# A quarter of the experts' tokens by gathered rows, dense products for the rest, and other products among PE's in attention and recurrence

### What does this kernel compute?

```python
xn = rmsnorm(h, norm1_g); z = xn @ w_in            # 1544 + 1824 + 2048 columns
y_fox  = fox_attention(fq, fk, fv, log_f)          # 8 heads of 64, causal, with decay
y_rwkv = rwkv7_time_mix(z_rwkv, ...)               # state scan over 528 steps, 8 heads
mixed  = sigmoid(z_gate[:, :D]) * (y_fox @ w_branch_fox) + sigmoid(z_gate[:, D:]) * (y_rwkv @ w_branch_rwkv)
h = (h + mixed @ w_out)[N_META:]
x_c = rmsnorm(h, norm2_g)
q = x_c @ w_q                                      # 8 heads x 256
t1, i1 = top_k(q[..., :128] @ sub_k1.T, 16); t2, i2 = top_k(q[..., 128:] @ sub_k2.T, 16)
top_s, pos = top_k(t1[..., :, None] + t2[..., None, :], 16)   # of 256 sums
ids = (i1 * 128 + i2)[pos]; gate = softmax(top_s)
hid = gelu(einsum('chkd,cd->chk', u[ids], x_c))
h = h + einsum('chk,chkd->cd', gate * hid, v[ids])
```

### Which lines change?

Tokens 0 to 383 keep the dense products, which become 384 columns wide (hidden layer), and 3 row tiles (last stage). For the last 128 tokens the picked rows of `u` and `v` are fetched by indirect DMA, 128 rows (one per token) at a time, 128 fetches from each table, and DVE makes dot products with the rows of `u` and adds the weighted rows of `v`. DVE takes over POOL's low parts; POOL issues the fetches. The last stage sums all 128 chunks in PSUM instead of adding groups of 4 on DVE. The top-k of sums has 88 candidates instead of 256. The projection has 27 tiles; the 16 gate tiles move into attention (10) and the recurrence's inputs (6), the attention branch into the recurrence. The preparation of attention moves into the projection, its mask product goes from float32 to bfloat16, and the hardware loops are unrolled.

```diff
+ND = 3
+TD = ND * P
+UPH = 12
+USLOT = 5
+GSLOT = 2
+NRC = PH * UPH + 2
+NCAND = 88
+GBUF_R = 8
+GBUF_E = 6
+ROWS_FROM = 2
 
...
+        "zG", "xh", "xl", "wh", "wl", "z_done", "w_lo", "gate_out"))
+    X = slice(N_META, T)
+
+    def product(pe, p):
+        g, k, s = p // KD, p % KD, (NFIRST + p // KD) % 3
+        if k == 0:
+            pe.wait_ge(w_lo, NFIRST + g + 1)
+            if g >= 2:
+                pe.wait_ge(gate_out, g - 1)
+        mm = matmul3(nc, g_ps[:, g % 2], (wh[:, s, k], wl[:, s, k]), (xh[:, k, X], xl[:, k, X]), k == 0, k == KD - 1)
+        if k == KD - 1:
+            mm.then_inc(z_done, 1)
+
...
+            score(0)
+            score(1)
+            for u in range(NU):
+                gate_product(pe, GATE_AT[u][0])
+                turn(u)
+                if u + 2 < NU:
+                    score(u + 2)
+                for p in GATE_AT[u][1:]:
+                    gate_product(pe, p)
+                values(u)
...
+            def fox_product(c, slot):
+                p = fox_piece(c, slot)
+                if p is None:
+                    return
+                m, k = p // PIECES, p % PIECES
+                if p == 0:
+                    pe.wait_ge(wb_in, 16)
+                if p % PIECES == 0 and m >= 1:
+                    pe.wait_ge(fox_out, m)
+                mm = nc.tensor.matmul(ps[:, FOX], wbf[:, k, m * P:m * P + P], yfT[:, k],
+                                      start=(k == 0), stop=(k == NP4 - 1))
+                if p % PIECES == PIECES - 1:
+                    mm.then_inc(fox_done, 1)
...
-    def split_lo(pool, m, s):
-        pool.wait_ge(u_hi, m + 1)
-        nc.gpsimd.tensor_tensor(ul[:, s], uraw[:, s], uh[:, s].bitcast(F32), ALU.subtract).then_inc(u_lo, 1)
...
+    def split_lo(dve, m):
+        dve.wait_ge(u_hi, m + 1)
+        nc.vector.tensor_tensor(ul[ring_slot(m)], uraw[ring_slot(m)], uh[ring_slot(m)].bitcast(F32),
+                                ALU.subtract).then_inc(u_lo, 1)
+
+    def product(pe, m, ks=range(KD)):
+
+        high, low = uh[ring_slot(m)], ul[ring_slot(m)]
         if ks[0] == 0:
             pe.wait_ge(u_lo, m + 1)
-            if isn(m, 2):
+            if m >= 2:
                 pe.wait_ge(hid_out, m - 1)
         for k in ks:
-            mm = matmul3(nc, h_ps[:, s], (uh[:, s, k], ul[:, s, k]), (x2h[:, k], x2l[:, k]), k == 0, k == KD - 1)
+            mm = matmul3(nc, h_ps[:, m % 2, 0:TD], (high[:, k], low[:, k]), (x2h[:, k, 0:TD], x2l[:, k, 0:TD]),
+                         k == 0, k == KD - 1)
...
         def _(pool):
+            for j in range((PH - 1) * TOPK):
+                pool.wait_ge(row_listed, j // TOPK + 1)
+                if j >= GBUF_R:
+                    pool.wait_ge(rows_eaten, j - GBUF_R + 1)
+                nc.gpsimd.indirect_dma_start(
+                    urows[:, j % GBUF_R], None, d["u_rows"],
+                    bass.IndirectOffsetOnAxis(ap=gidx[:, j:j + 1], axis=0)).then_inc(row_in[j % GBUF_R], 16)
+
...
+            def dot(h, k):
+
+                if h == 0:
+                    return
+                j = (h - 1) * TOPK + k
+                dve.wait_ge(row_in[j % GBUF_R], j // GBUF_R * 16 + 16)
+                if j > 0:
+                    dve.wait_ge(rows_eaten, j)
+                nc.vector.tensor_tensor_reduce(dump[:], urows[:, j % GBUF_R], x2t[:], 1.0, 0.0, ALU.mult, ALU.add,
+                                               hdot[:, j:j + 1]).then_inc(rows_eaten, 1)
+
+            def lo(h, j):
+
+                split_lo(dve, h * UPH + j + 2)
...
+            for h in range(PH):
+                for j in range(UPH):
+                    product(pe, h * UPH + j)
+                    if h < PH - 1:
+                        if j in (Q0, Q1):
+                            project(h + 1, (j - Q0) // 2)
+                        if j == SCORES:
+                            score(h + 1)
+            for m in range(PH * UPH, NRC):
+                product(pe, m)
...
+            pool.wait_ge(g_stored[1], 8 * 16)
+            for j in range(TOPK):
+                nc.gpsimd.indirect_dma_start(
+                    rows[:, j], None, d["u_rows"],
+                    bass.IndirectOffsetOnAxis(ap=gidx[:, LATE + j:LATE + j + 1], axis=0)).then_inc(rows_in, 16)
...
+            for n in range(STEPS):
+                b = n % 2
+                if n >= 2:
                     dve.wait_ge(placed, n - 1)
                 nc.vector.tensor_tensor(hot2[:, b], iota[:].unsqueeze(1).broadcast_to([P, TB, NK]),
-                                        picksT[:, 1, bass.ds(n * TB, TB)].unsqueeze(2).broadcast_to([P, TB, NK]),
+                                        picksT[:, 1, n * TB:n * TB + TB].unsqueeze(2).broadcast_to([P, TB, NK]),
                                         ALU.is_equal).then_inc(hot2_made, 1)
                 for t in range(TB):
-                    t1 = bass.ds(n * TB + t, 1)
+                    t1 = slice(n * TB + t, n * TB + t + 1)
                     nc.vector.tensor_scalar(hot1[:, b, t], iota[:], picksT[:, 0, t1], picksT[:, 2, t1],
                                             ALU.is_equal, ALU.mult).then_inc(hot1_made, 1)
-            for n in range(2):
-                step(n, n)
-            with dve.Fori(2, NQ * NS - 1, 2) as n:
-                for b in range(2):
-                    step(n + b, b)
+                if n % 4 == 3 and n // 4 <= BESIDE:
+                    split_lo(dve, NRC + n // 4)
+            split_lo(dve, TAIL + 1)
+            dve.wait_ge(rows_in, TOPK * 16)
+            for j in range(TOPK):
+                if j % 3 == 0 and TAIL + 2 + j // 3 < NCHUNK:
+                    split_lo(dve, TAIL + 2 + j // 3)
+                nc.vector.tensor_tensor_reduce(rows[:, j], rows[:, j], x2t[:], 1.0, 0.0, ALU.mult, ALU.add,
+                                               hdot[:, LATE + j:LATE + j + 1]).then_inc(dotted, 1)
+            dve.wait_ge(dotted, TOPK)
 
...
-                    pool.wait_ge(v_hi, g * GROUP + s + 1)
-                    nc.gpsimd.tensor_tensor(vl[:, b, s], vraw[:, s], vh[:, b, s].bitcast(F32), ALU.subtract).then_inc(v_lo, 1)
-            groups(pool, group)
+            pool.wait_ge(v_hi, 2)
+            for j in range(NPICK):
+                if j >= GBUF_E:
+                    pool.wait_ge(rows_eaten, j - GBUF_E + 1)
+                nc.gpsimd.indirect_dma_start(
+                    rows[:, j % GBUF_E], None, d["v"].rearrange("c p n -> (c p) n"),
+                    bass.IndirectOffsetOnAxis(ap=gidx[:, j:j + 1], axis=0)).then_inc(row_in[j % GBUF_E], 16)
...
+            def row(j):
+
+                dve.wait_ge(row_in[j % GBUF_E], j // GBUF_E * 16 + 16)
+                if j >= 1:
+                    dve.wait_ge(rows_eaten, j)
                 else:
-                    nc.vector.tensor_tensor(a, o_ps[:, o], a, ALU.add).then_inc(added, 1)
-
...
+            for c in range(NCHUNK):
+                s, b = c % VSLOT, c % WSLOT
+                dve.wait_ge(g_in[s], c // VSLOT * 32 + 32)
+                nc.vector.tensor_tensor(hid[:, s], hid[:, s], gm[:, s], ALU.mult).then_inc(w_done, 1)
+                dve.wait_ge(v_hi, c + 1)
+                if c >= WSLOT:
+                    dve.wait_ge(v_done, c - WSLOT + 1)
+                nc.vector.tensor_tensor(vl[:, b], vraw[:, s], vh[:, b].bitcast(F32), ALU.subtract).then_inc(v_lo, 1)
+                if c == 1:
+                    dve.wait_ge(gelu_done, 1)
+                    nc.vector.tensor_tensor(w_t[:], hid_t[:], gates_t[:], ALU.mult).then_inc(gated, 1)
+                if c >= ROWS_FROM:
+                    span = NCHUNK - ROWS_FROM
+                    for j in range((c - ROWS_FROM) * NPICK // span, (c - ROWS_FROM + 1) * NPICK // span):
+                        row(j)
+                dve.wait_ge(w_hi, c + 1)
+                nc.vector.tensor_tensor(wl[:, b], hid[:, s], wh[:, b].bitcast(F32), ALU.subtract).then_inc(w_lo, 1)
+
+            dve.wait_ge(h2_in, 16)
             for o in range(NB):
...
+            for c in range(NCHUNK):
+                b = c % WSLOT
+                pe.wait_ge(v_lo, c + 1)
+                pe.wait_ge(w_lo, c + 1)
                 for o in range(NB):
-                    pe.wait_ge(added, (g - 1) * NB + (o + 1))
-                    for s in range(GROUP):
-                        mm = product(b, s, o)
+                    i, h = slice(o // 2 * P, o // 2 * P + P), slice(o % 2 * 512, o % 2 * 512 + 512)
+                    mm = matmul3(nc, o_ps[:, o], (wh[:, b, i], wl[:, b, i]), (vh[:, b, h], vl[:, b, h]),
+                                 c == 0, c == NCHUNK - 1)
+                    if c == NCHUNK - 1:
+                        mm.then_inc(o_done, 1)
+                if c < NCHUNK - 1:
...
-        keep["G"] = nc.dram_tensor("G_scratch", (NK, NK, SEQ), F32, kind="Internal").ap()
-        keep["HID"] = nc.dram_tensor("HID_scratch", (NCHUNK, P, SEQ), F32, kind="Internal").ap()
+        keep["G"] = nc.dram_tensor("G_scratch", (NK, NK, TD), F32, kind="Internal").ap()
```

(187 more changed lines are left out.)

1455 lines of the change are left out of this document (670 added, 785 removed).

### Where does the old version spend its time?

How to read it: one execution, slowest core, us unless ns; L and a number is a source line. 1 busy time by engine, 2 the same in 40 slices (tenths; PEclk the granted TensorE clock), 3 DMA queues, 4 the chain that set the end, 5 groups by cost and what they waited for, 6 DMA issues and landing times. The chain is left out here.

```text
span 2624.5 us, 42397 instructions
## 1 busy us (share of the span) xinstructions
PE 2419.2 (92%) x15332; PEld 1996.3 (76%) x15332; DVE 1330.8 (51%) x2759; ACT 834.5 (32%) x1208; POOL 703.5 (27%) x323
## 2 busy tenths in 40 slices
PE   7999599677789989999999999999779999999999
PEld 7999477366674368888788888888658888888887
DVE  3222433544434163445643448898565555555554
ACT  3222422311113033333233335555422222222221
POOL 0000211000000034444343442222144444444442
PEclk9999755578779999999999999999989999999999
DMA  3222000000003043344333332466885555555552
GB/s 115 88 96 83 2 1 0 25 34 3 3 3 128 5 154 121 124 148 136 129 125 120 131 136 86 144 202 190 235 307 197 194 194 193 192 192 192 192 192 96
DMA packets 170943, 321.91 MB, mean 123 GB/s; under 512 B 12641, under 2 KB 79457, under 8 KB 169825
## 3 DMA queue, kind: packets, MB, share of 16 engines
q1 hardware_dynamic: 170848, 320.58, 36.4%
HBM read 249.19 MB, written 71.30 MB: 122 GB/s over the span
## 5 line engine op out<-in xcount | busy, mean ns | idle before, releaser
L1285 POOL TENSOR_TENSOR h_ul<-h_uraw,h_uh 128x1024 fp32r<-128x1024 f32 x128 | 310.4, 2427 | 582.3 <-ACT h_uh L1275 582.1
L1773 POOL TENSOR_TENSOR vl<-vraw,vh 128x1024 fp32r<-128x1024 f32 x128 | 321.7, 2525 | 382.5 <-ACT vh L1763 382.5
L72 PE MATMUL eo_ps<-vh,e_wh 128*128 128x512 f32 x1024 | 400.1, 391 | 25.1 <-DVE e_wl L1794 22.5
L72 PE MATMUL h_ps<-x2h,h_uh 128*128 128x512 f32 x1024 | 411.5, 402 | 11.8 <-POOL h_ul L1285 9.8
L74 PE MATMUL h_ps<-x2l,h_uh 128*128 128x512 f32 x1024 | 400.6, 391 | 0.0
L73 PE MATMUL h_ps<-x2h,h_ul 128*128 128x512 f32 x1024 | 399.8, 390 | 0.0
L73 PE MATMUL eo_ps<-vh,e_wl 128*128 128x512 f32 x1024 | 399.7, 390 | 0.0
L74 PE MATMUL eo_ps<-vl,e_wh 128*128 128x512 f32 x1024 | 399.6, 390 | 0.0
L1785 DVE TENSOR_TENSOR acc<-eo_ps,acc 128x512 f32<-128x512 f32 x248 | 170.7, 689 | 213.0 <-PE eo_ps L74 210.1
L72 PEld LDWEIGHTS eo_ps<-vh,e_wh 128*128 128x128 f32 x1024 | 192.9, 188 | 65.9 <-DVE e_wl L1794 25.9
L72 PEld LDWEIGHTS h_ps<-x2h,h_uh 128*128 128x128 f32 x1024 | 193.1, 189 | 50.5 <-POOL h_ul L1285 12.7
(11 more groups left out here) (272 smaller groups left out, 3857.3 us busy)
## 6 DMA issues: line engine op xcount, KB each, us to landing
h_uraw<-in_u SPq DMA_DIRECT2D x128, 512.0 KB, 3.5
vraw<-in_v SPq DMA_DIRECT2D x128, 512.0 KB, 3.5
HID_scratch<-h_hid SPq DMA_DIRECT2D x128, 256.0 KB, 2.0
G_scratch<-g_stage SPq DMA_DIRECT2D x16, 2048.0 KB, 9.7
gm<-G_scratch SPq DMA_DIRECT2D x128, 256.0 KB, 3.7
e_hid<-HID_scratch SPq DMA_DIRECT2D x128, 256.0 KB, 3.9
wraw<-in_w_z SPq DMA_DIRECT2D x43, 512.0 KB, 3.4
q_wraw<-in_w_q SPq DMA_DIRECT2D x16, 512.0 KB, 4.5
```

The lines of the kernel that those rows point to most:

```text
L72: nc.tensor.matmul(out, a[0], b[0], start=start, stop=False)
L1285: nc.gpsimd.tensor_tensor(ul[:, s], uraw[:, s], uh[:, s].bitcast(F32), ALU.subtract).then_inc(u_lo, 1)
L1773: nc.gpsimd.tensor_tensor(vl[:, b, s], vraw[:, s], vh[:, b, s].bitcast(F32), ALU.subtract).then_inc(v_lo, 1)
```

### How fast was the old version?

| what | value |
|---|---|
| median of 3 runs | 2614.91 us (2588.83 to 2638.71) |
| the profiled execution | 2626.34 us, its span 2624.5 us |
| busy: PE, PEld, DVE, ACT, POOL | 2419.2, 1996.3, 1330.8, 834.5, 703.5 us |
| projection | from 0 to 279 us |
| attention, its preparation first | 279 to 320, then 320 to 466 us |
| the recurrence's inputs, the recurrence | 466 to 521, 521 to 791 us |
| output, branches, second norm | 791 to 932 us |
| 512 KB of `u` or of `v`, issue to landing | 3.5 us (median) |

### Faster or slower?

Faster: a run takes 19.3% less time than it did.

The changed kernel took 2098.74 us (median of 10 runs, 2095.3 to 2101.49), the kernel before 2622.29 us (median of 10, 2588.83 to 2638.71): a difference of 524 us. The ratio of 0.807, with a 95% interval of 0.8039 to 0.81, is of the fast runs alone, which is why it isn't that of the two medians.

A forecast was written before the change was run, and what follows sets the result against it. PE was taken to bound projection and expert stages, with engines waiting in turn in attention. Gains of 145 (front part through output), 95, 88 and 135 sum to 463 us off 2615: 2150 us, 2040 to 2250 in 8 of 10 cases.

The forecast's parts named there:

- the front part: Projection and attention's preparation: 16 of 43 tiles leave, most of 41 us of preparation moves beside the projection; 115 us gained.
- The expert stages' bounds: Retrieval from 645 to 550 us, 95 gained; gate matrix from 338 to 250 with its chunks and steps, 88 gained.
- the hindrance: Retrieval: PE and DVE, each at about 500 us, hinder each other, so the stage takes 550 us.
- The last stage: Last stage: PE about 4.2 us a chunk, taken as 4.5 for DMA wanting about 340 GB/s; 575 us, 135 gained.
- The low parts: Retrieval: DVE takes about 98 low parts at 1.2 us, beside 112 dot products and the top-k, about 500 us.
- The recurrence: Recurrence, and output without the attention branch: 30 us gained together.
- Attention: Attention: added gate tiles load PE, fuller PE holds its clock near 1.00, the two effects cancel; 10 us gained.
- The other side: Whole kernel: 2705 us if 128-row gathers take twice 3.5 us, one after another; slower by over 2%: 0.03.

### Why was the prediction nearly right, and where it failed?

**The main cause.** The kernel got faster because PE paces the stages of the experts (busy for 96% of retrieval and 97% of the last stage after the change), and PE has a quarter fewer columns there: with the kernel before cut to 384 of 512 columns and nothing else, the experts of the other tokens left out, those three stages took 1469 us instead of 1692.5, 224 of the 524 us gained, and the whole 2407.69 us instead of 2630.86. Another 133 us lie between that and the changed kernel's 1336 us for the same stages: 22 in retrieval, 73 in the gate matrix, which the changed kernel makes for 384 tokens and not 512, and 38 in the last stage. How they divide among the changes wasn't measured. The rest is the front part: 125 us less until attention starts, 55 in the recurrence, and 10 lost in the stages between and behind. The 125 us fit the 16 of 43 projection tiles, 5.8 us each, and the 41 us of preparation that left that path, but no run took them apart.

**The expert stages' bounds.** For retrieval the prediction took three quarters of PE's time, 500 us, and 50 more because DVE and PE hinder each other. Measured were 541 us in sum, but with other parts: with the row work left out retrieval took 517 us, PE busy for 515 of them, and the row work adds 24. PE's time was taken 15 us too low and the hindrance too high, and the two misses partly cancel. For the gate matrix 250 us were forecast and 254 measured, which is in part luck: without the row work the stage took 231 us, and the other 23 are PE's wait at 16 late fetches of rows of `u`, for all of which DVE waits ahead of its next low part. No step foresaw it.

**The last stage: the step that was mis-sized.** The prediction saw that some 340 GB/s would be wanted and therefore took 4.5 us a chunk, 575 us, where PE alone asks for about 4.2. The demand was right (350 GB/s, the DMA engines busy for 0.96), but no charge was due: in the steady part chunks came every 4.08 us, PE's own pace (18 products 0.227 us apart), in a stage of 540.6 us. With each row of `v` fetched twice the rate went on to 400 GB/s and stood there, at 655 us for the stage; the limit lies above what the kernel asks for. This term was 34 us too dear, the largest miss in the sum. A busy share of 0.96 reads like a limit, but while PE leaves no gap and DVE waits 3.4 us in all for rows, the stage isn't paced by it.

**The low parts: right, for half a reason.** A low part is what is left of a chunk of `u` or `v` when its high part is subtracted. The sum priced it at 1.2 us on DVE, in time that DVE had, and 1.225 us were measured. It didn't say that POOL's low parts stop DVE: with those of `v` made on POOL again, in the last stage of the changed kernel alone, DVE's weighted row took 3110 ns on average instead of 1280, DVE, with fewer operations, was busy for 604 us instead of 434 and became what paces the stage, and the kernel took 2180.04 us, 81 more. The Trainium skill, "SBUF — State Buffer", section "Who interferes with whom", has the two engines share a pair of ports under an exclusive lock, so that the loser blocks fully; the trace agrees, as the one engine's operation stands until the other's has ended. What kept the forecast sound is that the kernel moves this work off POOL altogether. The 81 us are the price beside the row work; they are no part of the 133 us above, of which the last stage has only 38.

**The recurrence: the step that failed.** The recurrence, and the output without the attention branch, were to gain 30 us. They gained 62, 55 of them in the recurrence, and the branch among its steps isn't the cause: with the pieces of the branch left out altogether the recurrence took 213 us, with them 215. What made it faster is that PE no longer increments a semaphore, as an instruction of its own, ahead of its groups of products: with the increments back it took 267 us, against 270 before, and the whole kernel 2151.27 us. The prediction had no term for them: the part of the diff that is printed doesn't show them, but the kernel before has them and the changed one doesn't.

**Attention: right but for its 10 us.** The gate tiles were to load PE more and so to hold its clock near 1.00, two effects that cancel, with 10 us gained. The granted clock went to 0.98 from 0.56, and the stage took 146.5 us for 146: nothing gained, nothing lost. With nearly all of the tiles' products left out it took 146 us at 0.57. So some 70 us of products went in free, though PE had been busy for 93% of the stage before: at the low clock a busy share counts time that the higher clock gives back, as a product with the values took 286 ns at 0.98 and 405 at 0.57.

**The other side.** It was to come out slower if a fetch took twice 3.5 us and they came one after the other. The length came true, 7.5 us in the last stage, but not the condition beside it: one is issued every 4.08 us, so that about two are under way at a time, and DVE waited for them 3.4 us in all. Leaving out everything that the rows need took only 52 us off (2047.18 us).

### What carries over to other kernels?

Where PE fills a stage, cut its columns first, and let the work that replaces them run on engines and queues that wait anyway: the rows of a quarter of the tokens cost 52 us where a quarter of the columns gave 224. A busy share, of DMA at 0.96 or of PE at 0.91 and a low clock, says little by itself about a limit; what tells is who waits, or what the stage does when the load is doubled or taken out. And look in a diff for the small things it drops: 28 increments in each of the recurrence's 11 chunks were worth 52 us, as much as all the row work costs. Look also at what stands behind a wait in an engine's program: DVE's wait for 16 fetches held up a low part whose chunk was there, and PE stood for 23.6 us.

### What did the runs show of the hardware?

- A POOL subtraction of 128x1024 (2.4 us) held up a DVE product of 0.55 us to 3.28 us, though the product is recorded as starting 0.45 us earlier.
- The DMA engines moved 400 GB/s steadily, with 512 KB transfers of one queue and fetched rows of 4 KB of another mixed; 512 KB then landed after 13.3 us, for 6.9 at 350 GB/s. "DMA: Bandwidth & Descriptors" of the Trainium skill, section "Where 436 GB/s comes from", names about 358 GB/s as a core's share of HBM and 435 as the ceiling of the ports. The 400 here, in a launch on one core, lie above the first, so that one didn't bind; they lie below the second.
- With the gate tiles' products put into attention, where PE waits in turn with ACT and DVE, its granted clock was 0.98, near the upper of its two levels (1.2 and 2.4 GHz); without nearly all of them it was 0.57, near the lower. The stage took 146 us at either.
- An increment of a semaphore as an instruction of its own on PE cost about 0.17 us in the recurrence (52 us over 11 chunks of 28), with the lower clock that came with it (0.83 for 0.96).
